# Decoder trunk: a third fp32 tile at each stage's opening, reordered norm work, grouped gate product, other tap places

### What is the reference?

```python
for i in range(DEPTH):                      # 4 layers
    kind = i % 3                            # 0 GLA, 1 FoX, 2 convolution
    x = x + rmsnorm(mixer(rmsnorm(x, g[i, 0])), g[i, 1])
    x = x + rmsnorm(swiglu_ffn(rmsnorm(x, g[i, 2]), w1, w3, w2), g[i, 3])

def swiglu_ffn(h, w1, w3, w2):
    return (silu(h @ w1) * (h @ w3)) @ w2
# GLA's gate, rank 16:
logg = log_sigmoid((x @ wg1) @ wg2 + bg) / 16
# convolution: 31 taps, depthwise, over time
u = a * sigmoid(g);  y = conv(concat(buf, u), wdw) + bdw
```

### What was edited?

- LEAD goes from 2 to 3: the third tile of each stage is a plain fp32 product too, in a loop of its own behind the first two, followed by the sums over partitions. The fourth tile is now the one that goes half by half, with the spread between its halves.
- VectorE makes the low activations of the first half, then sums the squares, then makes those of the second half, with the reciprocal among them. The fifth tile's split is done at the end of the opening (before: behind the first evictions in the FFN); the loops behind it are turned accordingly. The spread of the first half in the last block of a stage is at its k = 7 and no longer at 8 where that block has 11 steps.
- GLA's gate product writes two copies of its 16 rows for each of four column groups, each group holding two of eight k; the second product contracts over all 128 rows, with eight copies of its weights and a factor 0.5.
- The convolution's shifted copies of tile 2 have a place of their own and are issued ahead of the last projection's end; those of tiles 4 to 7 are issued ahead of the loads of the output weights.

```diff
--- before.py
+++ after.py
...
         assert KF * TOK + SPLITS * 2 * KF2 * P <= 17664
-        wg2_sb = sil[0:RANK, 1, 0:GH * DK]
-        lowr = sil[0:RANK, 0, :]
+        GATE_GROUPS = P // 32
+        wg2_sb = sil[:, 1, 0:GH * DK]
+        lowr = sil[:, 0, :]
+        assert 2 * RANK == 32
...
         assert M1 + 4 * ST + 2 * P <= M1 + KD * TOK and M1 + KD * TOK + P <= KF * TOK
+        wg1_two = part(KD * TOK, KD * 2 * RANK).rearrange("p (k a r) -> p k a r", k=KD, a=2)
+        assert KD * TOK + KD * 2 * RANK <= M0
...
-            at = (C2, C2 + KD * TOK // 2, 0, KD * TOK // 2)[m % 4]
+            if m == 2:
+                return bflat[:, dw0 + 4 * TOK:dw0 + 4 * TOK + CG * (ZW + 1)].rearrange("p (g t) -> p g t", g=CG)
+            at = (C2, C2 + KD * TOK // 2, None, 0, KD * TOK // 2, C2, C2 + KD * TOK // 2, 0)[m]
...
         GLA_BANKS = (0, 2, 0, 2, 0, 2, 4, 6)
-        VEC_FOX = 32 + 16 * (1 + P // FH)
-        LEAD = 2
+        VEC_GLA = 16 * (1 + P // RANK)
+        VEC_FOX = VEC_GLA + 16 * (1 + P // FH)
+        LEAD = 3
...
                 sp.dma_start(wg1_sb[:], gla_wg1[j].rearrange("(k p) r -> p k r", p=P)).then_inc(vec_in, 16)
-                sp.dma_start(wg2_sb, gla_wg2[j]).then_inc(vec_in, 16)
+                for r in range(P // RANK):
+                    sp.dma_start(wg2_sb[r * RANK:(r + 1) * RANK, :], gla_wg2[j]).then_inc(vec_in, 16)
...
-                shifts(0)
-                shifts(1)
+                for m in range(3):
+                    shifts(m)
                 sp.wait_ge(blk_done, t.blk)
-                shifts(2)
                 shifts(3)
+                for m in range(4, KD):
+                    sp.wait_ge(shift_in[m % 4], 16 * TG * CG)
+                    if m > 4:
+                        sp.wait_ge(taps_used, m - 4 if m < KD - 1 else 4)
+                    shifts(m)
...
                     load(wo, KD, 0, m, m, blk_done, t.blk + m + 1 - RING)
-                for m in range(4, KD):
-                    sp.wait_ge(taps_used, m - 3)
-                    shifts(m)
...
                             column_sums(0)
-                        elif h == 1 and k == min(8, ktiles - 1):
+                        elif h == 1 and k == 7:
...
                     pe.wait_ge(x_done, LEAD)
-                for j in range(LEAD):
+                for j in range(2):
...
                             pe.wait_ge(x_done, x_total(t.post) - (2 - h) * KD + k + 1)
-                        for j in range(LEAD):
+                        for j in range(2):
...
-                pe.wait_ge(wlo_done, s0 + 3)
                 pe.wait_ge(acc_out[4], t.out[4])
+                for h in range(2):
+                    for k in range(KD):
+                        last = pe.matmul(acc[:, 4 + h, 0:HALF], ring[:, 2, k * P:(k + 1) * P], xT[:, k, HALVES[h]],
+                                         start=k == 0, stop=k == KD - 1)
+                last.then_inc(blk_done, 1)
+                norm_total(3)
...
+                pe.wait_ge(wlo_done, s0 + 4)
+                pe.wait_ge(acc_out[6], t.out[6] - 1)
...
                         for w, rhs in ((0, hi), (0, h_lo), (1, hi)):
-                            last = pe.matmul(acc[:, 4 + h, 0:HALF], wsp[:, 0, w, k * P:(k + 1) * P],
+                            last = pe.matmul(acc[:, 6 + h, 0:HALF], wsp[:, 1, w, k * P:(k + 1) * P],
...
                                              stop=k == KD - 1 and w == 1)
+                    if h == 0:
+                        spread()
...
                 t.h += 2 * KD
...
-                pe.wait_ge(wlo_done, s0 + 4)
-                pe.wait_ge(acc_out[6], t.out[6])
-                split_mm(1, 6, KD, 0, hi, h_lo, True, True, lambda k: norm_total(3) if k == 6 else None)
-                spread()
...
                 pe.wait_ge(acc_out[0], t.out[0])
-                for k in range(KD):
-                    for h in range(2):
-                        last = pe.matmul(acc[0:RANK, h, 0:HALF], wg1_sb[:, k, :], xT[:, k, HALVES[h]],
-                                         start=(k == 0), stop=(k == KD - 1))
+                for h in range(2):
+                    for k in range(KD):
+                        g = k % GATE_GROUPS
+                        last = pe.matmul(acc[32 * g:32 * (g + 1), h, 0:HALF],
+                                         wg1_two[:, k].rearrange("p a r -> p (a r)"),
+                                         xT[:, k, HALVES[h]], start=k < GATE_GROUPS, stop=k >= KD - GATE_GROUPS,
+                                         skip_group_check=True, tile_position=(0, 32 * g))
...
-                    low(2 + n, KD, s0 + 3 + n)
+                    if n == 1:
+                        low(3, KD, s0 + 4)
...
                         between(n)
-                for h in range(2):
-                    lows(h, range(KD))
-                t.hhi += 2 * KD
-                t.h += 2 * KD
+                lows(0, range(KD))
...
                     t.sum += 1
+                lows(1, range(6))
...
                 dve.reciprocal(rinv[:, 6:6 + PT + 1], rcol[:, 6:6 + PT + 1]).then_inc(rstd_done, 1)
+                lows(1, range(6, KD))
+                t.hhi += 2 * KD
+                t.h += 2 * KD
+                low(0, KD, s0 + 5)
...
                 stage_start(3 * j, 0, i_hi, (3 * j - 1, 3, hT) if j else None)
-                dve.wait_ge(vec_in, 32 + (VEC_FOX if j else 0))
+                dve.wait_ge(vec_in, VEC_GLA + (VEC_FOX if j else 0))
                 at = 12 * j * KD
-                dve.tensor_tensor(wg1_sb[:], wg1_sb[:], vecs[:, at:at + KD].rearrange("p (k r) -> p k r", r=1)
-                                  .to_broadcast([P, KD, RANK]), ALU.mult).then_inc(wgg_done, 1)
+                dve.tensor_tensor(wg1_two, wg1_sb[:].rearrange("p k (a r) -> p k a r", a=1)
+                                  .to_broadcast([P, KD, 2, RANK]), vecs[:, at:at + KD]
+                                  .rearrange("p (k a r) -> p k a r", a=1, r=1).to_broadcast([P, KD, 2, RANK]),
+                                  ALU.mult).then_inc(wgg_done, 1)
                 for n in range(2 * GH):
-                    if n + 2 >= RING:
+                    if n + 2 > RING:
...
                 dve.wait_ge(acc_full[0], t.full[0] + 1)
-                dve.tensor_tensor(two(lowr), acc[0:RANK, 0:2, 0:HALF], two(rstd[0:RANK, :]), ALU.mult)\
+                dve.scalar_tensor_tensor(out=two(lowr), in0=acc2(0), scalar=0.5, in1=two(rstd[:]),
+                                         op0=ALU.mult, op1=ALU.mult)\
...
-                with dve.Fori(0, KF // 2 - 1) as it:
-                    low(0, KD, it * RING + (s0 + 5))
+                def four(it):
...
                     gated(0, it + 1, it * 2 + (p0 + 2))
...
+                with dve.Fori(0, KF // 2 - 2) as it:
+                    four(it)
+                    low(0, KD, it * RING + (s0 + 9))
+                four(KF // 2 - 2)
...
                 for n in range(2 * KD):
-                    if n + 2 >= RING:
+                    if n + 2 > RING:
...
                 for n in range(RING, 2 * KD):
-                    low(n % RING, KD, s0 + n + 1)
+                    if n > RING:
+                        low(n % RING, KD, s0 + n + 1)
...
                 for m in range(KD):
+                    if m == 4:
+                        dve.wait_ge(taps_used, 3)
...
                     act.wait_ge(state_out, 16 * states[0])
-                    high(2, KD, 16 * (t.blk // RING + 1), t.blk - 1)
...
+                b0 = t.blk
                 if not t.post:
-                    for n in (2, 3):
+                    for n in range(LEAD, RING):
...
                 act.activation(big[:, 0:KD, HALVES[1]], xT[:, :, HALVES[1]], ACT.Square).then_inc(xs_done, 1)
+                high(0, KD, 16 * (b0 // RING + 2), b0 + 1)
...
                 stage_start(3 * j, 0, i_hi)
-                for n in range(RING, 2 * GH + 2):
+                for n in range(RING + 1, 2 * GH + 2):
...
-                with act.Fori(0, KF // 2 - 1) as it:
-                    for a in range(2):
-                        high(2 * a, KD, (it + (l0 + 2)) * 16, it * RING + (b0 + 2 * a + 3))
-                        silu(1 - a, it + (o[4 - 4 * a] + 1 + a))
-                        high(2 * a + 1, KD, (it + (l0 + 2)) * 16, it * RING + (b0 + 2 * a + 4))
+                def four(it):
...
+                    silu(1, it + (o[4] + 1))
+                    high(1, KD, (it + (l0 + 2)) * 16, it * RING + (b0 + 4))
+                    high(2, KD, (it + (l0 + 2)) * 16, it * RING + (b0 + 5))
+                    silu(0, it + (o[0] + 2))
+                    high(3, KD, (it + (l0 + 2)) * 16, it * RING + (b0 + 6))
...
+                with act.Fori(0, KF // 2 - 2) as it:
+                    four(it)
+                    high(0, KD, (it + (l0 + 3)) * 16, it * RING + (b0 + 7))
+                four(KF // 2 - 2)
...
                 stage_start(1, 0, i_hi)
-                for n in range(RING, 2 * KD + 2):
+                for n in range(RING + 1, 2 * KD + 2):
...
```

(2 more changed lines are left out.)

### What does the profiler show before the change?

How to read it: one execution, slowest core, us unless ns; L and a number is a source line. 1 busy time by engine, 2 the same in 40 slices (tenths; PEclk the granted TensorE clock), 3 DMA queues, 4 the chain that set the end, 5 groups by cost and what they waited for, 6 DMA issues and landing times.

```text
span 3261.7 us, 63178 instructions
## 1 busy us (share of the span) xinstructions
PE 3090.0 (95%) x26619; PEld 2839.4 (87%) x26619; DVE 1327.6 (41%) x1960; ACT 1047.3 (32%) x1535; POOL 201.0 (6%) x290
## 2 busy tenths in 40 slices
PE   7999999999999999899999997899999999999998
PEld 6888999999976666599999983789999888899998
DVE  3545544324450111254442444454432454644422
ACT  2433222222265444442222321532222343322222
POOL 1002000014000000020000200010000100200001
PEclk9999999999979999999999999999999999999999
DMA  3233323323204999922333234222332223423331
GB/s 103 71 97 104 91 85 91 98 63 89 80 29 185 356 389 388 358 78 78 90 91 98 72 88 107 62 71 86 90 100 83 65 64 98 123 77 90 94 95 46
DMA packets 479759, 377.08 MB, mean 116 GB/s; under 512 B 27945, under 2 KB 440030, under 8 KB 479612
## 3 DMA queue, kind: packets, MB, share of 16 engines
q1 hardware_dynamic: 466544, 358.22, 34.7%
q10 hardware_dynamic: 11020, 16.22, 1.4%
q0 software_dynamic: 2048, 0.53, 0.2%
HBM read 348.81 MB, written 17.26 MB: 112 GB/s over the span
## 4 chain that ended last, share of the span: by engine, by line
PE 88%; ACT 4%; DVE 3%; SPq 1%; issue 1%; POOL 1%; ACTq 0%; DMA 0%; POOLq 0%; DVEq 0%
PE acc L923 63%; PE acc L993 4%; PE acc L1488 3%; PE acc L1457 2%; PE acc L1529 2%; PE acc L957 2%; PE acc L1004 1%; SPq L748 1%; ACT mix L2865 1%; PE acc L1051 1%; PE acc L1368 1%; PE acc L1649 1%; DVE wsp L1742 1%; PE acc L1472 1%; PE acc L1420 1%
## 5 line engine op out<-in xcount | busy, mean ns | idle before, releaser
L1742 DVE TENSOR_TENSOR wsp<-ring,wsp 128x1024 fp32r<-128x1024 f32 (+1 forms) x344 | 455.8, 1326 | 1126.3 <-ACT wsp L2493 1126.2
L923 PE MATMUL acc<-h_hi,wsp 128*128 128x272 f32 x5248 | 879.7, 289 | 24.1 <-DVE wsp L1742 24.1
L923 PE MATMUL acc<-h_lo,wsp 128*128 128x272 f32 x4192 | 874.9, 290 | 0.0
L2493 ACT ACTIVATE wsp<-ring 128x1024 fp32r<-128x1024 f32 (+1 forms) x344 | 384.3, 1119 | 1384.6 <-PE acc L923 1330.8
L923 PEld LDWEIGHTS acc<-h_hi,wsp 128*128 128x128 f32 x5248 | 745.0, 190 | 24.5 <-issue 24.5
L923 PEld LDWEIGHTS acc<-h_lo,wsp 128*128 128x128 f32 x4192 | 669.6, 191 | 0.0
L923 PE MATMUL acc<-i_hi,wsp 128*128 128x272 f32 x2432 | 419.3, 294 | 23.0 <-DVE wsp L1742 18.5
L923 PE MATMUL acc<-g_hi,wsp 128*128 128x272 f32 x2640 | 438.7, 288 | 0.0
L923 PEld LDWEIGHTS acc<-i_hi,wsp 128*128 128x128 f32 x2432 | 353.5, 194 | 25.9 <-DVE wsp L1742 10.6
L923 PEld LDWEIGHTS acc<-g_hi,wsp 128*128 128x128 f32 x2640 | 371.7, 188 | 0.0
L923 PE MATMUL acc<-g_lo,wsp 128*128 128x272 f32 x1320 | 272.4, 288 | 0.0
(11 more groups left out here) (414 smaller groups left out, 3130.9 us busy)
## 6 DMA issues: line engine op xcount, KB each, us to landing
ring<-in_ffn_w SPq DMA_DIRECT2D x176, 512.0 KB, 3.8
mix<-in_cache_fox_v SPq DMA_DIRECT2D x96, 512.0 KB, 9.6
mix<-in_cache_fox_k SPq DMA_DIRECT2D x92, 512.0 KB, 9.0
ring<-in_ffn_w SPq DMA_DIRECT2D x64, 704.0 KB, 4.4
big<-in_cache_fox_k SPq DMA_DIRECT2D x32, 512.0 KB, 8.1
big<-in_cache_fox_v SPq DMA_DIRECT2D x32, 512.0 KB, 12.8
ring<-in_conv_w SPq DMA_DIRECT2D x24, 512.0 KB, 4.0
mix<-big SPq DMA_DIRECT2D x128, 67.4 KB, 2.1
```

The source lines that it names most:

```text
L923: last = pe.matmul(acc[:, bank + h, 0:HALF], wsp[:, s, w, k * P:(k + 1) * P], rhs[:, k0 + k, h * HALF:(h + 1) * HALF], start=start and k = ...
L1742: dve.tensor_tensor(wsp[:, s, 1, 0:tiles * P], ring[:, slot, 0:tiles * P], wsp[:, s, 0, 0:tiles * P], ALU.subtract).then_inc(wlo_done, 1)
L2493: act.activation(wsp[:, slot % SPLITS, 0, 0:tiles * P], ring[:, slot, 0:tiles * P], ACT.Copy)\
```

### How long did it take before?

| what | value |
|---|---|
| median of 3 runs | 3252.77 us |
| the profiled execution's time | 3263.29 us |
| its span | 3261.7 us |
| TensorE (PE) busy | 3090.0 us, 95% |
| VectorE (DVE) busy | 1327.6 us, 41% |
| ScalarE (ACT) busy | 1047.3 us, 32% |
| GpSimd (POOL) busy | 201.0 us, 6% |
| chain that ended last | PE 88%, ACT 4%, DVE 3% |
| mean granted clock | 0.971 |

### Did it help?

Change in run time: -2.3%.

The changed kernel takes 3180.43 us (median of 4 runs, 3177.11 to 3182.28), the kernel before 3255.38 us beside it; the ratio is 0.9766, with an interval from 0.9753 to 0.9779. That is 75 us less, 31 us more than was forecast and outside the stated range.

A forecast was written before the change was run, and what follows sets the result against it. TensorE, busy 95% of the span, was taken as the bound. Openings -20 us, gate product -11 and convolution taps -15 made -46, less some 2 for queue and clock: 3252.8 - 44 = 3208.8 us, predicted 3209, between 3194 and 3227.

The forecast's parts named there:

- the clock term: Whole kernel: some 2 us charged as a loss for queue and clock effects, taken off the 46 us gain.
- FFN openings, net of the dearer third tile: Four FFN stage openings: third tile 1.4 us dearer, gap behind the fourth shrinks; about 4.5 us net each, 18 us.
- Mixer openings: Openings of the mixer stages: gaps shorter or waiting for other work, so about 4 us gained together.
- The third scaled tile at the start: Kernel start: GpSimd must scale a third tile before TensorE begins, about 2.4 us lost.
- Gate product: Two gate products: four column groups side by side cut 272 columns to a quarter, about -11 us; softplus chain starts earlier.
- Convolution's copies: Convolution taps: issuing shifted copies earlier moves the last copy about 19 us forward; counted as -15 us.
- The way to a slower kernel: VectorE's queue delays fifth and sixth tiles, fp32 costs 11 us, groups don't overlap, copies issue-bound: about 3262 us; slower 0.03.

### Why was the prediction wrong?

The direction was right and the time was not: a gain of 44 us was forecast (3209 us, at best 3194 us) and 75 us came. The main cause of the measured outcome is TensorE without a gap at the stages' openings (an opening reaches from the stage's first products to its fifth weight tile). That is worth 46.6 us in the profiled executions of the two kernels: 30.2 us of opening time and 16.4 us of faster products behind it, since a stage used to begin with TensorE partly at the lower clock. The grouped gate product gives 12.1 us and the earlier copies 16.2 us in the same executions, 74.9 us together. The step that failed is the clock term: the prediction summed the gaps by their length alone and put the clock at a small loss, where it gave 16.4 us. The mixer openings were mis-sized besides, 4 us for 11.8 us. Of the 31 us missed the first is 18.4 us (the 16.4 us and the 2 us charged) and the second 7.8 us; the gate product and the copies add 2.3 us.

- **FFN openings, net of the dearer third tile: right.** 4.5 us each were forecast, 18 us in all; 4.6 us each were measured, 18.4 us. The fp32 tile took 7.33 us for a forecast of 7.4 us, and the wait of some 6 us ahead of the fifth tile vanished. With the fifth tile's split put back behind the evictions TensorE waited 2.9 us again in each FFN, and the kernel took 3208.2 us instead of 3180.4 us. With the spread (the small products that put the scales on all partitions) put back behind the fourth tile the fifth waited 1.5 us and the sixth 0.7 us, and the kernel took 3208.5 us; by the ratios to the kernel before beside it (0.9836, with the whole change 0.9766) 23 us were given back. So the whole gain needs both moves: of 6.7 us that an FFN gained with its body, 2.3 us were left with the late split and 4.0 us with the late spread.
- **The clock behind a gap: this step failed; 16.4 us were missing, and it was counted with the wrong sign.** The prediction charged 2 us for "queue and clock effects" and gave no source for it. In one FFN opening of the kernel before TensorE did 0.9 us of work in 6.9 us, and the first 5 us behind held 23 records at a granted clock of 0.53, against 42 at 1.00 in the changed kernel. The four FFN bodies (the 2910 products behind an opening) fell from 1466.8 to 1458.2 us in sum, and the first products of the four mixers lost 7.8 us too. With the FFN gaps of the kernel before filled with useless products, each body took 364.7 us where it had taken 365.9 to 367.3 us, and the kernel got faster (0.9962, interval 0.9946 to 0.9978): this shows the cause for the FFNs. For the mixers it rests on the granted clock of the first 5 us behind their openings, 0.66, 0.66, 0.50 and 0.66 before and 1.00 in all four after; with the spread put back alone, waits of some 2 us and more came back in three of them and 0.66, 0.64 and 0.66 with them. The Trainium skill describes it on the page "TensorE: Matmul & The Clock Gate", section "HAM oscillation — how this bites in real kernels": a stretch in which TensorE waits can throttle it again, and the next tile then starts cold. The traces agree, with 0.50 to 0.66 in the 5 us behind most waits of 1.9 to 6.0 us, and add that it isn't certain: with part of each FFN gap filled, equal waits of 1.9 us were followed by a body at full speed once and by a slower one three times.
- **Mixer openings: mis-sized, 4 us against 11.8 us.** The convolution alone gave 5.1 us. Its transposes wait for VectorE's evictions, and its fifth tile for the split behind those: before TensorE waited 3.4, 1.7 and 2.8 us for these, after 0.3, 2.1 and 0.6 us (the last for ScalarE). The prediction took it as bound by other work, yet that work too starts when the scales are there. The first GLA layer gave 2.7 us from TensorE's first product on, FoX 1.9 us and the last GLA layer 2.1 us.
- **The third scaled tile at the start: right.** 2.4 us were forecast as lost. GpSimd took 6.79 us for three tiles where two took 4.74 us, 2 us more. The two profiled executions hide it: TensorE began at 27.9 us with the change and at 29.0 us before, as the work ahead of GpSimd ended 3.2 us earlier. Where GpSimd began as early with two tiles (20.9 us, with the copies moved alone), TensorE began at 26.0 us; where it began at some 24 us, TensorE began at 28.9 to 29.5 us with two tiles and at 31.0 and 31.1 us with three. So some 2 us are paid either way.
- **Gate product: near.** 11 us were forecast for writing it on four column groups. The product fell from 7.45 to 2.04 us in each layer, 3.7 times less, and 1 us of that went to a longer wait for its eviction. Alone it made the kernel 6.8 us faster by the medians and 9 us by the ratio (0.9972, interval 0.9959 to 0.9984); the stretch from it to the third projection lost 12.1 us over both layers, alone as with the whole change, and the granted clock behind it rose from 0.91 to 1.00 in the first of them. The Trainium skill, page "TensorEngine Tiling (Array Packing)", section "Theoretical Speedup", gives up to 4x where the small dimension is 32 or less. The trace agrees with 3.7x.
- **Convolution's copies: right.** 15 us were forecast; the new order and places of the copies alone gave 16.7 us (0.9939, interval 0.9919 to 0.9959), and TensorE's waits for them fell from 17.1 to 2.8 us in the changed kernel. Issuing was the limit: in the kernel before 64 issues took 43.8 us while the taps ran, and 11 us of issue stood against 7 us of products for each tile.
- **The way to a slower kernel did not come.** A longer queue on VectorE was to delay the fifth and sixth tiles; in the changed kernel VectorE had the fifth tile's split in an FFN done about 5 us before TensorE asked for it.

Not settled: with the fifth tile's split put back, 18 of the 28 us lost lie in the openings and bodies; whether the other 10 us are its doing is not shown. The two profiled executions differ by 86 us; 7 us of that lie in FoX's prompt attention, which no edit touches. Its two parts took 186.2 to 194.1 us in eight executions, with either opening, and the time of the first part goes with the granted clock of its last 60 us: 130.4 us at 0.68 and 0.73, some 125 us at 0.79 and 0.80, 124.2 us at 0.88. What tips it wasn't tried. And no run kept the new order with the third tile split, so what the third fp32 tile alone is worth is not known.

### What carries over to other kernels?

Where TensorE is the limit, price a gap as its length plus what the clock takes behind it: here 1.3 to 2.8 us more behind a gap of some 6 us, on top of the gap. A dearer operation can be part of what closes the gap: here an fp32 tile 1.3 us dearer, together with the earlier spread and split, left an FFN opening 4.6 us shorter and its body some 2 us faster. And look at each stage's first eviction, since the scales it needs set when banks and splits come, so moving the small products that spread them ahead by half a tile moves what follows: with this move undone alone 23 us of the 75 were lost by the ratios, 28 us by the medians.

### What was not expected of the hardware?

- A kernel got faster by doing more: 60 useless fp32 products in four gaps brought the ratio to 0.9962; 8.1 us of the gain lie in the products behind the gaps, which ran at a granted clock of 1.00.
- The lower clock after a wait is not decided by the wait's length alone. Four waits of 2.9 us in one execution were followed by granted clocks of 0.66, 0.50, 1.00 and 0.66 over 5 us, four of 1.9 us by one fast body and three slow ones; four openings with 1.5 us and 0.7 us of waiting stayed at 1.00, while in the same execution two waits of 1.96 us in the GLA layers were followed by 0.66.
- An fp32 product of 272 columns costs two records of 0.23 us, 0.46 us, and three fp32r products cost 0.38 us: the plain tile is 1.2 times as dear as the split one, but needs none of ScalarE's 1.1 us and VectorE's 1.3 us for the split.
